# The first eight weight chunks issued on ScalarE's DMA queue instead of SyncE's

## What was changed

SyncE no longer interleaves the first group's eight weight chunks with the first eight chunks of x. ScalarE issues them on its own DMA queue, behind the parameters and ahead of its table load.

```diff
@@ block.sync
             for n in range(2 * KD):
                 h, k = divmod(n, KD)
                 sp.dma_start(xraw[n][:, :], io["xT"][k * P:(k + 1) * P, h * HALF:(h + 1) * HALF]).then_inc(l_x[n], 16)
-                if h == 0:
-                    load("main", k)
             sp.dma_start(cst[:, :, :], io["cst"]).then_inc(l_cst, 16)
@@ block.scalar
             act.dma_start(prm[:, :], io["prm"]).then_inc(l_prm, 16)
+
+            for n in range(KD):
+                act.dma_start(main_raw[n][:, :], source(("main", n))).then_inc(l_main[n], 16)
             nc.scalar.preload_act_table_set("natural_log_exp_and_others")
```

## What the kernel has to compute

```python
u = rmsnorm(h, norm_g[l])
z = jnp.einsum('bsd,de->bse', u, w_in[l])
(rg_x, rg_gate, fq, fk, fv, ff, f_gate,
 mq, mk, mv, mi, mf, mo, m_gate) = jnp.split(z, splits, axis=-1)
y_rg = rglru(rg_x, ...) * jax.nn.silu(rg_gate)
y_fox = forgetting_attention(fq, fk, fv, ...) * jax.nn.silu(f_gate)
y_ml = mlstm(mq, mk, mv, mi, mf, mo, ...) * jax.nn.silu(m_gate)
h = h + jnp.einsum('bse,ed->bsd', concatenate([y_rg, y_fox, y_ml]), w_out[l])
gate = jax.nn.sigmoid(jnp.einsum('bsd,de->bse', rmsnorm(h, ple_norm_g[l]), w_ple_gate[l]))
h = h + gate * jnp.einsum('bsp,pd->bsd', p[l], w_ple[l])
```

## Baseline

| | before |
|---|---|
| median of 3 runs | 421.94 us (420.39 to 442.69) |
| profiled execution, slowest core (core 3) | 418.8 us span |
| spans of the 8 cores | 411.3 to 418.8 us |
| busy PE / DVE / ACT / POOL | 91% / 56% / 45% / 37% |
| DMA, mean over the span | 100 GB/s, 41.89 MB |
| chain that ended last | PE 62%, DVE 21%, DMA 7%, ACT 7% |

### Profiler output for the unedited kernel

How to read it: one execution, slowest core, us unless ns; L and a number is a source line. 1 busy time by engine, 2 the same in 40 slices (tenths; PEclk the granted TensorE clock), 3 DMA queues, 4 the chain that set the end, 5 groups by cost and what they waited for, 6 DMA issues and landing times.

```text
span 418.8 us, 4799 instructions; the slowest of 8 cores (411.3 to 418.8 us)
## 1 busy us (share of the span) xinstructions
PE 382.0 (91%) x1754; PEld 298.7 (71%) x1754; DVE 232.8 (56%) x369; ACT 188.9 (45%) x337; POOL 153.7 (37%) x137
## 2 busy tenths in 40 slices
PE   1997999999199999599998999999999999999695
PEld 1884776688068677487886787878777878888574
DVE  2899897679998776915256241222226425101674
ACT  3993417565538769224143241022126236323654
POOL 0679000748703004814644643634300241553100
PEclk9999999999689999989999999999999999999899
DMA  6994032013001063221465312312227712235441
GB/s 173 257 310 166 2 106 96 0 26 102 25 25 25 28 175 77 76 50 52 107 178 155 82 45 53 99 50 75 77 77 190 237 56 94 77 101 129 170 129 50
DMA packets 22726, 41.89 MB, mean 100 GB/s; under 512 B 2640, under 2 KB 2896, under 8 KB 22704
## 3 DMA queue, kind: packets, MB, share of 16 engines
q1 hardware_dynamic: 22144, 40.90, 33.8%
q10 hardware_dynamic: 560, 0.69, 0.5%
HBM read 41.06 MB, written 0.52 MB: 99 GB/s over the span
## 4 chain that ended last, share of the span: by engine, by line
PE 62%; DVE 21%; DMA 7%; ACT 7%; issue 1%; SPq 0%; DVEq 0%; ACTq 0%
PE pA L409 11%; PE pA L411 11%; PE pA L410 11%; DVE xl L1171 5%; DMA main_raw<-in_w_all 4%; PE pV L593 3%; DVE main_l L1164 3%; DMA xraw<-in_xT 2%; DVE zx L1252 2%; PE pO L411 2%; PE pO L409 2%; PE pO L410 2%; PE pT L582 2%; PE pS L563 2%; PE pS L573 2%; PE pS L574 2%
## 5 line engine op out<-in xcount | busy, mean ns | idle before, releaser
L400 POOL TENSOR_TENSOR own_l<-own_raw,own_h 128x512 fp32r<-128x512 f32 x68 | 90.5, 1336 | 72.9 <-ACT own_h L1083 69.0
L409 PE MATMUL pA<-main_h,xh 128*128 128x512 f32 x240 | 100.2, 418 | 0.4 <-DVE main_l L1164 0.4
L411 PE MATMUL pA<-main_h,xl 128*128 128x512 f32 x240 | 94.2, 393 | 0.0
L410 PE MATMUL pA<-main_l,xh 128*128 128x512 f32 x240 | 93.9, 391 | 0.0
L396 POOL CAST own_h<-own_raw 128x512 fp32r<-128x512 f32 x48 | 38.0, 792 | 114.0 <-DMA own_raw<-in_w_own 113.9
L411 PEld LDWEIGHTS pA<-main_h,xl 128*128 128x128 f32 x240 | 45.2, 188 | 10.0
L409 PEld LDWEIGHTS pA<-main_h,xh 128*128 128x128 f32 x240 | 45.4, 189 | 9.6 <-issue 1.5
L410 PEld LDWEIGHTS pA<-main_l,xh 128*128 128x128 f32 x240 | 45.4, 189 | 8.1 <-issue 0.7
L1164 DVE TENSOR_TENSOR main_l<-main_raw,main_h 128x512 fp32r<-128x512 f32 x56 | 42.3, 793 | 15.0 <-ACT main_h L788 14.6
L788 ACT ACTIVATE main_h<-main_raw 128x512 fp32r<-128x512 f32 x56 | 33.2, 624 | 18.2 <-DMA main_raw<-in_w_all 17.7
L1014 ACT ACTIVATE vt<-pA,stat 128x256 f32<-128x256 f32 x16 | 7.6, 474 | 52.8 <-PE pA L411 52.7
(11 more groups left out here) (312 smaller groups left out, 722.6 us busy)
## 6 DMA issues: line engine op xcount, KB each, us to landing
own_raw<-in_w_own SPq DMA_DIRECT2D x48, 256.0 KB, 2.6
main_raw<-in_w_all SPq DMA_DIRECT2D x40, 256.0 KB, 5.0
xraw<-in_xT SPq DMA_DIRECT2D x16, 256.0 KB, 11.1
own_raw<-in_w_out SPq DMA_DIRECT2D x16, 256.0 KB, 3.1
main_raw<-in_w_out SPq DMA_DIRECT2D x8, 256.0 KB, 6.5
late_raw<-in_w_gate SPq DMA_DIRECT2D x8, 256.0 KB, 5.8
main_raw<-in_w_gate SPq DMA_DIRECT2D x8, 256.0 KB, 4.5
own_raw<-in_w_ple SPq DMA_DIRECT2D x4, 256.0 KB, 2.6
```

The costliest lines, as they stand in the source:

```text
L400: g.tensor_tensor(own_l[i][:, :], own_raw[i][:, :], own_h[i][:, :], ALU.subtract).then_inc(s_osp, 1)
L409: mm(bank, st_h, mv_h, start=first, stop=False)
L410: mm(bank, st_h, mv_l, start=False, stop=False)
L411: return mm(bank, st_l, mv_h, start=False, stop=last)
```

## A guess before measuring

The prediction took the stage as bound first by ScalarE's start, then by VectorE. It weighed delays of 0.5 us and 4.6 us, all passed on, to about 2 us, giving 423.9 us, range 420.3 to 428.5.

## Timing with the edit

New time over old: 1.0074, so slower.

The changed kernel took 423.08 us (median of 8 runs, 421.48 to 425.10), the kernel before 421.14 us beside it (8 runs, 419.20 to 442.69; 420.39 us without the longest). The ratio is 1.0074, 95% interval 1.0046 to 1.0102: 3.1 us slower by the ratio, 1.9 us by the medians, 2.7 us with the 442.69 left out. In a second comparison the same two kernels gave 1.0017, interval 0.9985 to 1.0049. The loss is small: clear of the noise in the first comparison, not told apart from none in the second.

The account below looks back on a forecast made before the run.

Parts of the forecast that it names:

- the main mechanism: At the start: eight issues ahead of ScalarE's table load delay ScalarE and VectorE's unbroken run, weighed to about 2 us.
- the step on how the chunks land: Early loads: 6 MB over two queues should land x and weight pairs at about the same pace, freeing nothing late.
- the worse branch (4.6 us): Both queues share SyncE's stall: last weight issue ends at 11.9 us, ScalarE starts at 13.2, VectorE's run 4.6 us late.
- the one at 432 us: ScalarE's issues wait on all 16 of x, to 17.3 us; VectorE's run ten microseconds late; over 2% slower: 0.06.
- the likelier branch: ScalarE's queue stalls at its sixth issue: ScalarE starts near 9.0 us, VectorE's run at about 13.5, 0.5 us late.
- the end of the issues: ScalarE's last weight issue ends near 7.8 us: 0.75 plus five of 0.46, a stall of 2.1, three of 0.85.
- The weighed 2 us: Delay of VectorE's unbroken run: cases of 0.5 us and 4.6 us late, weighed to about 2 us.
- All of such a delay passes on.: After VectorE's unbroken run: its last difference releases PE at 42.48 us and PE runs on, so the whole delay remains.

## Looking back

### Why the prediction was right, and where it was not

The forecast was 423.9 us and within 2%; measured were 423.08 us and a ratio of 1.0074 [1.0046, 1.0102], with 1.0017 [0.9985, 1.0049] in a second comparison. The direction and the main mechanism held; the step on how the chunks land did not.

**The main cause of the outcome** is that the eight weight issues hold ScalarE's table load from 1.19 us to 7.78, so that ScalarE gets to its work later, and VectorE behind it. (These are means over three profiles of each kernel and eight cores.) ScalarE rounds the third x chunk, which releases the stretch in which VectorE works without a gap, at 12.42 us instead of 11.09, 1.3 us later, and the first matmul of the next weight group (group 1) comes at 76.52 us instead of 75.07. With the loads left as they were and ScalarE merely held to 7.8 us, the third chunk was rounded at 12.38 us and the kernel took 1.0058 [1.0014, 1.0102] of before. A second thing stands right behind the first and is nearly enough by itself: with two queues in flight the first weight chunk (w0) lands at 9.14 us instead of 7.13. With only three weight chunks on ScalarE's queue ScalarE was free at 2.7 us, and the third chunk was still rounded at 12.01, the kernel taking 1.0041 [1.0007, 1.0074]. The two don't add: in the changed kernel ScalarE waits for w0 on 2 of 24 cores only, by 0.1 to 0.2 us. Shorter issues alone would gain little, for w0 lands only just before it is used: at the third chunk the two kernels are 0.4 us apart.

**ScalarE's issues, step by step.** I had them end near 7.8 us if its queue stalled by itself, and at 11.9 if the two queues shared the stall, so that the first rounding would start at 9.0 or 13.2. In the first profile they ended at 8.5 us on the slowest core, and the table load began at 6.5 to 9.4 us over the eight. The stall is shared in time: on that core one issue of each engine hung for 1.85 us, from 3.3 us on. But it did not last twice as long for two queues, so the worse branch (4.6 us) didn't happen, and neither did the one at 432 us, which needed ScalarE's issues to wait for all of x.

**"Pairs of x and weights should still land at about the same pace."** This step failed. In the kernel before, SyncE's queue carries x0, w0, x1, w1 in that order; they land at 5.48, 7.13, 9.03 and 10.01 us in the mean, and ScalarE rounded w0 at 5.70 us on a core whose parameters came early. In the changed kernel w0 lands at 9.14, behind x1 (8.88), and the last weight chunk at 22.73 instead of 20.79. With three weights on a second queue, x0 came as early, but ScalarE stood waiting for w0 until 8.87 us, 3.91 us of it idle; in the mean of the cores w0 was rounded at 9.30 us instead of 7.17. The landings read as if the engines served both queues side by side, so that a chunk shares them with the next one of the other queue. Putting w0 back behind x0, with two weight chunks left on ScalarE's queue, moved the wait to x1 (1.43 us on one core; it landed at 10.57 us in the mean) and left the third chunk at 12.26. The Trainium skill, page "DMA: Bandwidth & Descriptors", section "Issuing engines are not separate DMA queues", says that DMAs started by different engines run on the same 16 DMA engines and interleave, and that several issuers save only the time of issuing. The trace agrees: from 7 to 13 us the DMA engines were 0.99 busy before and 1.00 after. In its section "Queues, rings and completion order" the page has each DMA engine take its queues in turn, a packet at a time; the late w0 agrees with that, though the turns themselves are in no row here. The failed step did not spoil the total, because ScalarE was held to about w0's landing anyway. That is luck: nothing in the prediction weighed one against the other.

**The size of the stage's delay.** I forecast 0.5 us for the likelier branch, and weighed it with the worse one to about 2 us. Measured were 1.3. The mis-sized term is the end of the issues. In each pair of neighbouring cores one gets its first data 1.5 to 3.4 us later than the other, and I had counted from the rows of such a late core. Against it stand the late cores of the changed kernel: in the twelve of three profiles the issues end at 8.8 us in the mean, not 7.8, and the first rounding starts at 10.1, not 9.0. I had one issue of 2.1 us, the sixth, and three of 0.85 behind it; on the slowest core of the first profile the fourth took 1.16 and the fifth 1.86, and the four behind them 0.51 to 1.12. (I had also read SyncE's later issues as 0.64 to 0.84 us; they went down to 0.43.) Against this, ScalarE and VectorE need about 4.1 us from the first rounding to the unbroken run, not 4.4. Late and early cores lose nearly the same at the third chunk, 12.22 to 13.48 and 9.97 to 11.36 us. The weighed 2 us lie near the measured loss because an undersized likely branch and a bad one that didn't come averaged out, not because either was sized well. That too is luck.

**"All of such a delay passes on."** Up to group 1 it does: 1.3 us at the third chunk became 1.4 at VectorE's last difference of x (42.65 us instead of 41.21) and 1.45 at group 1's first matmul, and a hold to 12.8 us made 6.3 us of both the third chunk and group 1. Behind that the totals seem to disagree: the ratio of 1.0074 stands for 3.1 us, and the mean of the cores' spans is 3.1 us longer in the three profiles of each kernel, while the second comparison has 416.4 us against 415.1, or 1.3 us, and the kernel with two weight chunks on ScalarE's queue took 0.9991 [0.9957, 1.0025] of before, although its third chunk was as late (12.26 us). Part of this goes with the granted TensorE clock. Over the 38 comparable executions of the kernel before that ran beside the experiments, the mean span of the eight cores is about 6 us longer for each 0.01 less of their mean granted clock (correlation -0.76). The kernel with two weight chunks was granted 0.9824, the kernel before beside it 0.9807. Set against that line, it is 1.2 us longer than before, the changed kernel 1.1 and 1.3 us in its two comparisons, the kernel with three weight chunks 1.6, and the one with w1 to w7 and the constants 1.4, each give or take 0.3 us. These are estimates from a correlation, and for the first comparison the line is that of the other comparisons, as the clocks of the kernel before are not on record there. Why one kernel was granted more clock than another is not shown. They fit a delay that passes on about one for one. The kernel held to 7.8 us comes out at 2.3 us, where its group 1 was 2.0 late. The one comparable execution with the hold to 12.8 us was 8.6 us longer for 6.3, and whether a long delay grows stays open. At this size the trace of the stage is a better witness than the total.

### What to carry to other kernels

A second DMA queue on an engine that has work at the start costs that engine the issues, stalls included, before its first instruction: count them up to its table load. It also changes the order in which data lands (here w0 behind x1): keep in one queue, in order, what the first steps need, as long as the DMA engines are full anyway. And read a start-up change as the mean over all cores: a stage's start repeated within 0.4 us between profiles, while single cores of one profile lie 2.4 to 3.4 us apart. And set the granted clocks of two kernels beside their times before a few tenths of a per cent are read as a gain or a loss.

### What the runs showed of the hardware

- One core of each pair gets its first data later. In all three profiles of the kernel before, ScalarE's first rounding began at 4.1 to 5.1 us on one core of each pair (0 and 1, 2 and 3, 4 and 5, 6 and 7) and at 6.6 to 8.1 us on the other. Which one is early changes between executions: 1, 2, 4, 7 in the first, 0, 3, 4, 6 in the second, 0, 3, 5, 7 in the third. The changed kernel keeps the pattern in its issues, with table loads at 6.5 to 6.9 us on one core of each pair and 8.6 to 9.4 on the other in the first profile.
- In the changed kernel the longest issues come on both issuing engines at once: 1.85 us on SyncE at 3.31 us and 1.86 us on ScalarE at 3.33 us, where SyncE alone had one of 2.10 us at 3.06. The other late cores of that profile show the same (2.29 and 2.31 us, 2.17 and 2.18, 2.08 and 2.09). On the early cores no issue of ScalarE took over 1.1 us.
- A 256 KB chunk issued at 1.18 us on ScalarE's queue was waited for until 8.87 us with x on the other queue, while the same chunk, issued at about the same time between two of x on SyncE's queue, was there by 5.70 us. In the mean of eight cores and three profiles each, it landed at 9.14 us in the changed kernel and at 7.13 us before.
